# Transposing own projection groups by halves, waiting once for two wide chunks, and repacking SBUF for one more weight slot

## What was changed

- Own groups other than gate, up and down: ScalarE copies only partitions 0 to 63 of the bank to `accs`, VectorE adds partitions 64 to 127 to it (scaled where the copy was), and TensorE transposes the 64x128 blocks instead of multiplying 128x128 blocks by `two`. These are 17 groups (q, yr, or, oa, xq, xo) of 4 blocks each. Gate, up and down stay as they were.
- A wide group's two chunks that stand next to each other are waited for once, for both low parts, ahead of the first.
- Memory is laid out anew: `barred` takes the place of `valid` (and is made later), `sums` and the squares share space with other tiles, the working tiles start at 140.875 KB. There are 11 slots from the start instead of 10, and one more than before in every later part except between the keys' transposes of the cross-attention and its scores, since R13 opens later.
- The first keys' squares, norm and transposes come 7 chunks later (KEY_LAG 4 to 11), GpSimd folds the recurrent branch's squares ahead of the second bias read, and `cols` is loaded behind the first weight load.

```diff
-KEY_LAG = [4, 2]
+KEY_LAG = [11, 2]
...
-PLACES = {**{f"R{n}": 64 + 8 * n for n in range(10)}, "R10": 196.875, "R11": 180.75, "R12": 188.75, "R13": 144, "R14": 204.875, "R15": 212.875,
-          "W0": 16, "W1": 24, **{f"X{n}": 32 + 8 * n for n in range(4)}}
-OPENS = {**{f"R{n}": -1 for n in (0, 1, 2, 3, 4, 5, 6, 7, 14, 15)}, "R8": LAST["xr0"] + 4, "R9": LAST["xr0"] + 4,
-         "R10": GATE_C[1] + HALF, "R11": OT_C[1] + 1, "R12": OT_C[1] + 1, "R13": KMT_C + 1,
+WORK = 140.875
+PLACES = {**{f"R{n}": 60.875 + 8 * n for n in range(10)}, "R10": WORK + 56.875, "R11": WORK + 32.75, "R12": WORK + 40.75,
+          "R13": WORK + 4, "R14": WORK + 64.875, "R15": WORK + 72.875, "R16": WORK + 48.875,
+          "W0": 12.875, "W1": 20.875, **{f"X{n}": 28.875 + 8 * n for n in range(4)}}
+OPENS = {**{f"R{n}": -1 for n in (0, 1, 2, 3, 4, 5, 6, 7, 10, 14, 15)}, "R8": LAST["xr0"] + 4, "R9": LAST["xr0"] + 4,
+         "R16": GATE_C[1] + HALF, "R11": OT_C[1] + 1, "R12": OT_C[1] + 1, "R13": XQ_C + 2,
          **{n: LAST["xv"] for n in ("W0", "W1", "X0", "X1", "X2", "X3")}}
...
+IN_ONE = {}
+for _g in WIDE:
+    for _i in range(0, KC, 2):
+        _c, _d = AT[_g, _i], AT[_g, _i + 1]
+        IN_ONE |= {(_g, _c): 2} if _d == _c + 1 else {(_g, _c): 1, (_g, _d): 1}
...
-            valid, barred, share = sb("valid", [P, S]), sb("barred", [P, S]), sb("share", [P, 2])
+            valid, share = sb("valid", [P, S]), sb("share", [P, 2])
+            barred = valid
             cols, dcol = sb("cols", [P, NCOLS]), sb("dcol", [P, 88])
             ms, rs, ss = sb("ms", [P, NFACT]), sb("rs", [P, NFACT]), sb("ss", [P, NFACT])
             diag, sm = sb("diag", [T, T]), sb("sm", [P, 2, 8])
-            sums = sb("sums", [P, KT * S])
-
...
+        def work(kb, name, shape):
+            return at(WORK + kb, name, shape)
+
+        xo, x2T, tok = work(0, "xo", [P, KD, T]), work(0, "x2T", [P, KD, T]), work(4, "tok", [P, TB, NB])
+        kT, kmT = work(8, "kT", [P, 4, S]), work(8, "kmT", [P, XH, M])
+        bias, vm = work(12, "bias", [P, 4, S]), work(12, "vm", [P, TB, NB])
+        qT, sq = work(16, "qT", [P, H, 2 * T]), work(16, "sq", [P, KD, T])
+        q_sq, y_sum, sums = work(20, "q_sq", [P, 4, 2 * T]), work(20, "y_sum", [P, 2, T]), work(20, "sums", [P, KT * S])
+        qmT, qm_sq = work(20, "qmT", [P, XH, T]), work(21, "qm_sq", [P, XH, T])
+        h_own, xp = work(22, "h_own", [P, RT, T]), work(22, "xp", [P, 2, M])
+        yT, xpT = work(24, "yT", [P, RT, T]), work(24, "xpT", [P, 2, TB, 2 * T])
+        tok_sq = work(22, "tok_sq", [P, TB, NB])
+        onehot, bias_row, rel = work(26, "onehot", [NBUCK, ROW]), work(27.25, "bias_row", [H, ROW]), work(28.5, "rel", [NBUCK, H])
...
-            sp.dma_start(cols[:, :], A["cols"]).then_inc(cols_in, 16)
...
-                    if slot == "R10":
+                    if slot == "R16":
...
                     if slot == "R13":
 
-                        b, r = AUX[("kmt", 1)]
+                        b, r = AUX[("xs",)]
...
+                if c == 0:
+                    sp.dma_start(cols[:, :], A["cols"]).then_inc(cols_in, 16)
...
-            powers("k0")
+            powers("k0", "k1")
+            pool.wait_ge(y_squared, 1)
+            fold(y_sq, RT, y_sum, y_summed)
+            powers("r")
 
             b, r = AUX[("qk", 1)]
             pool.wait_ge(aux_free[b], r + 1)
             read_bias(1)
-            powers("k1")
-            pool.wait_ge(y_squared, 1)
-            fold(y_sq, RT, y_sum, y_summed)
-            powers("r", "o0", "q1")
+            powers("o0", "q1")
...
-                if g == "xk":
-                    pe.wait_ge(mem_lo, KT * (i + 1))
+                if g == "xk" and (g, c) in IN_ONE:
+                    pe.wait_ge(mem_lo, KT * (i + IN_ONE[g, c]))
...
             def ready(g, i, c, k):
 
-                if c in BY_TILE or k == 0:
-                    n = k + 1 if c in BY_TILE else KT
-                    if g == "xr0":
-                        pe.wait_ge(x_lo, KT * i + n)
-                    pe.wait_ge(lo_ready, KT * WIDE_AT[c] + n)
+                if c in BY_TILE:
+                    pe.wait_ge(x_lo, KT * i + k + 1)
+                    pe.wait_ge(lo_ready, KT * WIDE_AT[c] + k + 1)
+                elif k == 0 and g == "xr0":
+                    pe.wait_ge(x_lo, KT * (i + 1))
+                    pe.wait_ge(lo_ready, KT * (WIDE_AT[c] + 1))
+                elif k == 0 and (g, c) in IN_ONE:
+
+                    pe.wait_ge(lo_ready, KT * (WIDE_AT[c] + IN_ONE[g, c]))
...
+            def turn_half(to, n):
+
+                for f in range(4):
+                    mm = pe.transpose(to[:, f * T:(f + 1) * T], accs[0:T, n, f * P:(f + 1) * P], ident[0:T, 0:T])
+                return mm
...
-                    mm = turn(to, key[1] if kind == "d" else STAGE.index(g) % 2)
+                    if kind == "d":
+                        mm = turn(to, key[1])
+                    else:
+                        mm = turn_half(to, STAGE.index(g) % 2)
...
+                if g == "k0":
+
+                    act.wait_ge(h_ready, 2)
+                act.activation((tok_sq if g == "xk" else key_sq)[:, :, :], tok[:, :, :], ACT.Square).then_inc(tok_squared, 1)
...
-                act.activation(accs[:, n % 2, :], bank(g)[:, :], ACT.Copy, scale=scale).then_inc(acc_free[BANKS[g][0][0]], 1)
+                act.activation(accs[0:T, n % 2, :], bank(g)[0:T, :], ACT.Copy, scale=scale).then_inc(half_ready, 1)
...
-                if c == 9:
-
-                    dve.wait_ge(small_in, 32)
-                    dve.tensor_scalar(barred[:, :], valid[:, :], MASKED, -MASKED, ALU.mult, ALU.add).then_inc(barred_ready, 1)
...
                 if c in BIASED_C:
+                    if c == BIASED_C[0]:
+
+                        dve.wait_ge(x_masked, 2)
+                        dve.wait_ge(small_in, 32)
+                        dve.tensor_scalar(barred[:, :], valid[:, :], MASKED, -MASKED, ALU.mult, ALU.add).then_inc(barred_ready, 1)
                     dve.wait_ge(bias_in, 32 * (BIASED_C.index(c) + 1))
...
+            def add_half(g, scale):
+
+                n = STAGE.index(g)
+                dve.wait_ge(half_ready, n + 1)
+                b, at = BANKS[g][0][0], accs[0:T, n % 2, :]
+                if scale is None:
+                    dve.tensor_tensor(at, acc[b][T:2 * T, :], at, ALU.add).then_inc(acc_free[b], 1)
+                else:
+                    dve.scalar_tensor_tensor(out=at, in0=acc[b][T:2 * T, :], scalar=scale, in1=at, op0=ALU.mult, op1=ALU.add)\
+                       .then_inc(acc_free[b], 1)
+
+            def own_halves(c):
+                for i in range(2):
+                    if c == LAST[f"q{i}"] + LEAD:
+                        add_half(f"q{i}", dc(C_R2)[0:T])
+                    if c == LAST[f"yr{i}"] + LEAD:
+                        add_half(f"yr{i}", dc(C_R2)[0:T])
+                for j in range(4):
+                    if c == LAST[f"or{j}"] + LEAD:
+                        add_half(f"or{j}", None)
+                    if c == LAST[f"oa{j}"] + LEAD:
+                        add_half(f"oa{j}", None)
+                    if c == X3_C[j] + 1:
+                        add_half(f"xo{j}", None)
+                if c == LAST["xq"] + LEAD:
+                    add_half("xq", factor("x2")[0:T])
```

More of the change, by code:

```diff
@@ L319, in build @@
             diag, sm = sb("diag", [T, T]), sb("sm", [P, 2, 8])
-            sums = sb("sums", [P, KT * S])
-        w_hi = at(16, "w_hi", [P, RING, KT, NB], F32R)
-        xT = at(32, "xT", [P, KD, XW], F32R)
+        w_hi = at(12.875, "w_hi", [P, RING, KT, NB], F32R)
+        xT = at(28.875, "xT", [P, KD, XW], F32R)
         raw = {s: at(kb, f"raw_{s}", [P, 2 * KT, NB]) for s, kb in PLACES.items()}
         w_lo = {s: at(kb, f"w_lo_{s}", [P, 2 * KT, NB], F32R) for s, kb in PLACES.items()}
-        srcT = at(128, "srcT", [P, KD, S])
+        srcT = at(124.875, "srcT", [P, KD, S])
@@ L329, in build @@
         memT = [at(PLACES[s], f"memT{i}", [P, KD // 2, S]) for i, s in enumerate(MEM_SLOT)]
[L332 to L354, removed]
@@ L357, in build @@
-        hT = at(156, "hT", [P, KF, T])
-        gate = at(167.5, "gate", [P, 2, 4 * T])
-        x3_own, y_out = at(170, "x3_own", [P, KO, T]), at(172, "y_out", [P, KO, T])
+        def work(kb, name, shape):
[3 more added lines that the diff above has]
+        bias, vm = work(12, "bias", [P, 4, S]), work(12, "vm", [P, TB, NB])
@@ new lines, in build @@
+        two_w, os_sq = work(26, "two_w", [P, 2, 2, T]), work(27, "os_sq", [P, 2, P])
+        ident_w, xoT, x_sum = work(26, "ident_w", [P, 2, 2 * T]), work(27, "xoT", [P, XH, T]), work(28, "x_sum", [P, 2, T])
+        xrT = [work(28.75, "xrT0", [P, HALF, CONV - 1 + S]), work(32.8125, "xrT1", [P, HALF, CONV - 1 + S])]
+        xc, ga, gx = work(36.875, "xc", [P, HALF, S]), work(40.875, "ga", [P, HALF, S]), work(44.875, "gx", [P, HALF, S])
+        gaw, gxw = work(48.875, "gaw", [P, RT, P]), work(52.875, "gxw", [P, RT, P])
@@ new lines, in build @@
```

(35 more changed lines are left out.)

## The computation

```python
h = rmsnorm(x, attn_norm)
q, k, v, xr, yr = split(h @ w_in)                    # 2048 -> 5 x 1024
o_attn = diff_attention(rms(q), rms(k), v, rel_bias, lam)   # 8 heads, chunk-causal
o_rnn  = rmsnorm(rg_lru(conv(xr)) * gelu(yr), rnn_out_norm)
x = x + concat([subln(o_attn), o_rnn]) @ w_out
x = x + cross_attention(rmsnorm(x), mem)             # xq_w, xk_w, xv_w, xo_w, 256 memory tokens
g, u = split(rmsnorm(x, ffn_norm) @ w_gate_up)       # 2048 -> 2 x 5632
out = x + (silu(g) * u) @ w_down
```

## The kernel as it stood

| | before |
|---|---|
| median of 3 runs | 627.43 us |
| lowest, highest | 627.03, 673.16 us |
| profiled execution | 632.87 us, span of the slowest core 631.0 us |
| spans of the 8 cores | 622.5 to 631.0 us |
| PE, PEld busy | 563.1 us (89%), 299.2 us (47%) |
| DVE, ACT, POOL busy | 172.3 us, 188.1 us, 56.8 us |
| DMA | 198.71 MB, mean 315 GB/s |
| chain that ended last | PE 67%, DMA 29% |

### Profiler output for the unedited kernel

The page is one execution under the profiler, slowest core; times in us unless marked ns, Lnnn a source line. Parts: engine busy times, 40 slices in busy tenths (PEclk is TensorE's granted clock), DMA queues, the critical chain, the costliest instruction groups (busy, mean ns, idle before and its releaser), DMA issues.

```text
span 631.0 us, 6357 instructions; the slowest of 8 cores (622.5 to 631.0 us)
## 1 busy us (share of the span) xinstructions
PE 563.1 (89%) x2530; PEld 299.2 (47%) x2530; DVE 172.3 (27%) x267; ACT 188.1 (30%) x312; POOL 56.8 (9%) x71
## 2 busy tenths in 40 slices
PE   2999999999999999999999999999996776777675
PEld 1776666766666666565743433343431221222121
DVE  2695466485524862134111000000000000000000
ACT  3845684756417662234120100101100000000000
POOL 3030030302301320012002000000000000000000
PEclk9999999999999999999868888888899999999999
DMA  8999999998687899999899999999999999999995
GB/s 242 312 339 339 332 311 333 329 326 263 205 269 246 269 319 316 341 321 333 279 316 335 327 349 342 344 325 324 341 342 339 333 336 334 340 338 338 341 334 196
DMA packets 29093, 198.71 MB, mean 315 GB/s; under 512 B 3288, under 2 KB 4184, under 8 KB 5768
## 3 DMA queue, kind: packets, MB, share of 16 engines
q1 hardware_dynamic: 27792, 195.38, 93.2%
q0 software_dynamic: 752, 2.27, 1.5%
q10 hardware_dynamic: 520, 0.66, 0.3%
HBM read 197.38 MB, written 0.92 MB: 314 GB/s over the span
## 4 chain that ended last, share of the span: by engine, by line
PE 67%; DMA 29%; SPq 1%; ACT 1%; DVE 1%; POOL 1%; issue 1%; DVEq 0%; ACTq 0%
PE acc L678 29%; DMA raw_R<-in_w_gate_up 16%; DMA raw_R<-in_w_down 11%; PE acc L666 10%; PE acc L668 9%; PE acc L667 9%; PE aux L691 3%; DMA raw_R<-in_w_in 2%; PE acc L691 2%; PE aux L702 1%; PE aux L745 1%; PE aux L762 1%; PE aux L770 1%; SPq L495 1%; PE aux L746 1%
## 5 line engine op out<-in xcount | busy, mean ns | idle before, releaser
L678 PE MATMUL acc<-raw_R,x2T 128*64 128x512 f32 x544 | 138.9, 658 | 20.1 <-DMA raw_R<-in_w_gate_up 20.1
L666 PE MATMUL acc<-w_hi,xT 128*128 128x512 f32 x256 | 107.1, 418 | 12.6 <-DVE xT L1188 12.6
L668 PE MATMUL acc<-w_hi,xT 128*128 128x512 f32 x256 | 102.0, 398 | 0.0
L667 PE MATMUL acc<-w_lo_R,xT 128*128 128x512 f32 x256 | 101.9, 398 | 0.0
L1507 DVE TENSOR_TENSOR w_lo_R<-raw_R,w_hi 128x1024 fp32r<-128x1024 f32 x63 | 80.2, 1285 | 77.9 <-ACT w_hi L1163 77.6
L678 PEld LDWEIGHTS acc<-raw_R,x2T 128*64 128x64 f32 x544 | 39.9, 148 | 107.7 <-issue 79.7
L1163 ACT ACTIVATE w_hi<-raw_R 128x1024 fp32r<-128x1024 f32 x63 | 64.5, 1049 | 13.0 <-DMA raw_R<-in_w_in 8.2
L666 PEld LDWEIGHTS acc<-w_hi,xT 128*128 128x128 f32 x256 | 49.2, 192 | 39.4 <-issue 26.7
L1478 DVE TENSOR_TENSOR hT<-gate,acc 128x256 f32<-128x256 f32 x11 | 4.6, 422 | 221.5 <-ACT gate L1137 221.5
L1132 ACT ACTIVATE accs<-acc,rs 128x512 f32<-128x512 f32 x22 | 15.1, 688 | 144.5 <-PE acc L678 144.5
L668 PEld LDWEIGHTS acc<-w_hi,xT 128*128 128x128 f32 x256 | 49.2, 192 | 11.3
(11 more groups left out here) (193 smaller groups left out, 415.6 us busy)
## 6 DMA issues: line engine op xcount, KB each, us to landing
raw_R<-in_w_gate_up SPq DMA_DIRECT2D x64, 1024.0 KB, 32.5
raw_R<-in_w_in SPq DMA_DIRECT2D x39, 1024.0 KB, 22.9
raw_R<-in_w_out SPq DMA_DIRECT2D x16, 1024.0 KB, 7.3
raw_X<-in_w_gate_up SPq DMA_DIRECT2D x16, 1024.0 KB, 32.3
raw_R<-in_w_down SPq DMA_DIRECT2D x15, 1024.0 KB, 33.6
raw_W<-in_w_gate_up SPq DMA_DIRECT2D x8, 1024.0 KB, 31.2
raw_R<-in_xk_w SPq DMA_DIRECT2D x4, 1024.0 KB, 6.3
raw_R<-in_xv_w SPq DMA_DIRECT2D x4, 1024.0 KB, 10.8
```

What stands on the lines that cost most here:

```text
L666: pe.matmul(to, x_h, hi[:, k, :], start=first, stop=False)
L667: pe.matmul(to, x_h, lo[:, k, :], start=False, stop=False)
L668: mm = pe.matmul(to, x_l, hi[:, k, :], start=False, stop=last)
L678: mm = pe.matmul(bank(g)[k * T:(k + 1) * T, :], stationary(g, tiles[n]), raw_of(c)[:, k, :], start=i == 0, stop=n >= len(tiles) - KT)
```

## On the chip

New time over old: 1.0269, so slower.

| | before | after |
|---|---|---|
| median of 4 runs | 627.61 us | 644.38 us |
| profiled execution, span of the slowest core | 632.87, 631.0 us | 644.63, 642.8 us |
| ratio after to before | | 1.0269, 95% interval 1.0249 to 1.0289 |
| PE, DVE, ACT busy | 563.1, 172.3, 188.1 us | 542.7, 181.7, 186.3 us |

The kernel is 16.8 us slower.

A forecast was written before the change was run, and what follows sets the result against it. TensorE was taken as the limit until about 340 us, the DMA from 380 us on, ending with the last load. Gains of 10 + 1.5 + 3.1 + 0.5 less 3 made 12 us, hence 615.5 us, range 608 to 623.

The forecast's parts named there:

- the one wait for two chunks: At TensorE's wide chunks: half the waits gone, a gain of about 1.5 us.
- The late keys: First keys seven chunks later: ScalarE's copy of the second keys waits, costing 3 us of TensorE idle, once.
- The transposes: 68 blocks of the 17 groups transposed on TensorE: 10 us of its work gone, nearly all before 320 us.
- the DMA's gaps before 340 us: In the DMA queue: gaps larger than the summed gain, so the gain can be passed on.
- VectorE would find room for the additions: On VectorE: its 17 additions find room, as it is busy 26.9 us of 40.
- The slot: One more MB loaded ahead when the DMA becomes the limit: 1.05 MB at 337 GB/s, a gain of 3.1 us.
- The strongest way to the other side: Denser TensorE at 0.81 clock from 200 us: 23 us cost, about 640 us; over 2% slower had chance 0.03.
- The earlier load of weights ahead of `cols`: At the first weight load, put ahead of cols: a gain of about 0.5 us.

The follow-up runs named there:

- the halves alone: The kernel before with only the own groups' halves added on VectorE and transposed on TensorE: 628.68 us, ratio 0.9937 to the kernel before.

## Review

### Why the prediction was wrong

A gain of 12 us (615.5 us, range 608 to 623) was forecast, and the kernel became 16.8 us slower.

**The main cause: the one wait for two chunks.** The change makes TensorE wait once for the low parts of both chunks of a pair, ahead of the first. This was entered as a gain of 1.5 us, and it costs 15 to 17 us. Put alone into the kernel before, it made the ratio 1.0233 (1.0203 to 1.0264); taken out of the changed kernel, it brought the ratio from 1.0269 to 0.9994. With only the pairs of the second value group (v1) waited for chunk by chunk, the changed kernel had 1.0151 (1.0124 to 1.0177), so these pairs cost about 1.2% and all others about 1.6%. The traces show how. In the kernel before, VectorE makes the two low parts of a pair with other work between them, and TensorE starts the first chunk long before the second is ready. VectorE, then TensorE, before:

```profile
202.49 1.23 DVE L1507 TENSOR_TENSOR w_lo_R<-raw_R,w_hi 128x1024 fp32r<-128x1024 f32 x1 [2.13 <-ACT w_hi L1163]
...
205.25 0.86 DVE L1367 SCALAR_TENSOR_TENSOR lg<-aux,rs,bias 128x256 f32<-128x256 f32 x2
...
207.87 1.21 DVE L1507 TENSOR_TENSOR w_lo_R<-raw_R,w_hi 128x1024 fp32r<-128x1024 f32 x1
```
```profile
206.49 1.10 PE L770 MATMUL aux<-two_w,lg 128*128 128x64 f32 x8
207.41 0.48 PE L666 MATMUL acc<-w_hi,xT 128*128 128x512 f32 x1
```

After, VectorE does the same list in the same time, 10.6 us later:

```profile
213.06 1.23 DVE L1560 TENSOR_TENSOR w_lo_R<-raw_R,w_hi 128x1024 fp32r<-128x1024 f32 x1 [2.15 <-ACT w_hi L1188]
...
215.83 0.86 DVE L1420 SCALAR_TENSOR_TENSOR lg<-aux,rs,bias 128x256 f32<-128x256 f32 x2
...
218.45 1.22 DVE L1560 TENSOR_TENSOR w_lo_R<-raw_R,w_hi 128x1024 fp32r<-128x1024 f32 x1
```
```profile
216.75 1.10 PE L792 MATMUL aux<-two_w,lg 128*128 128x64 f32 x8
219.72 0.50 PE L680 MATMUL acc<-w_hi,xT 128*128 128x512 f32 x1 [1.87 <-DVE w_lo_R L1560]
220.06 0.39 PE L681 MATMUL acc<-w_lo_R,xT 128*128 128x512 f32 x1
220.29 0.39 PE L682 MATMUL acc<-w_hi,xT 128*128 128x512 f32 x1
...
220.80 0.63 PE L681 MATMUL acc<-w_lo_R,xT 128*128 128x512 f32 x1
221.23 0.63 PE L682 MATMUL acc<-w_hi,xT 128*128 128x512 f32 x1
```

Before, the first chunk starts at 207.41 us, while its partner's low part is only being written (207.87 to 209.08). After, TensorE is done with its small step at 217.85 and sits idle 1.87 us until 219.72, though the first low part has been there since 214.3. Then a second price follows: the products start 0.23 us apart, and from 220.80 us 0.43 us apart until 224.2 us. About 1 us behind the end of the gap the granted clock fell to the lower of its levels, 1.2 GHz instead of 2.4 (a mean of 0.52 at 220.8 to 224.2 us). The Trainium skill, TensorE: Matmul & The Clock Gate, Part 1: The HAM clock gate, says that a gate in front of the engine halves its clock or leaves it full, by how busy the engine has lately been. The trace agrees here, with 0.23 and 0.43 us for 512 columns; the 0.81 of cores 4 and 5 of the kernel before, steady from 340 to 450 us, is neither of the two. Eight products at up to 0.2 us more each are 1.6 us, nearly as much as the gap itself. With the wait alone in the kernel before, gaps of 9.9 us became a loss of 14.6 us (2.33% of 627.6).

**The forecast gain of the wait did not exist.** This is the step that failed most. It read the 4.3 us by which the first product of a tile took longer than the third (84.6 against 80.3 us) as the price of waiting at each chunk. In the kernel before two wide chunks follow one another at the same 0.23 us from product to product as within a chunk, wait and all (the last product of one starts at 210.03 us, the first of the next at 210.26); the longer first product stands where TensorE comes from an own chunk or a small step (0.48 us at 207.41, 0.39 at 210.26). After, the first product still has 426 ns against 406 for the others, before 418 against 398: the same 20 ns. A wait that is already met costs nothing here, so there was nothing to win, and the forecast put the cost of the joint wait at nothing: it never asked how far ahead the second low part is at each pair.

**The late keys: right in kind, sized too small.** With the first keys 7 chunks later, ScalarE was to hold up TensorE for 3 us, once. With the late keys alone the kernel took 1.31% more (1.0103 to 1.0158), 8.2 us. ScalarE and TensorE after:

```profile
151.71 1.27 ACT L913 ACTIVATE tok<-acc,rs 128x512 f32<-128x512 f32 x2 [12.52 <-PE aux L722]
...
154.38 1.05 ACT L929 ACTIVATE key_sq<-tok 128x1024 f32<-128x1024 f32 x1
...
156.28 1.25 ACT L1008 ACTIVATE kT<-aux,dcol 128x512 f32<-128x512 f32 x2
```
```profile
150.59 1.04 PE L722 MATMUL aux<-ident,tok 128*128 128x128 f32 x8
151.56 1.08 PE L692 MATMUL acc<-raw_R,xo 128*64 128x512 f32 x4
157.01 1.26 PE L711 MATMUL aux<-ident,accs 64*128 64x64 f32 x8 [4.38 <-ACT kT L1008]
```

ScalarE can copy the second keys only behind the first keys' transposes (150.59), and does two conversions, the squares and the recurrent branch's copy before it empties the transposes' banks at 156.28. TensorE's next small step needs such a bank, and it waits 4.38 us. The gap is half as long again as the forecast one. The rest of the 8.2 us is the clock: with the late keys alone it had a mean of 0.74 over the 20 us around the gap, and 0.50 at 157 to 160 us. The forecast had a low clock only as a risk where TensorE is *busier*; here it fell where TensorE had been *idle*.

**The transposes: right for TensorE, half of it lost on the way to the end.** 10 us of TensorE's work were forecast to go, and a step went from 1.00 to 0.46 us, 9 us over 17 steps. With the halves alone the kernel gained 0.63% (0.9916 to 0.9958), 4.0 us. The failed step is that the saving lies nearly all before 320 us, that the DMA's gaps before 340 us are larger than it, and that all of it can therefore be passed on. With the halves alone the DMA has no gap left from 240 us on (share 0.99 at 240 to 290 and 1.00 at 290 to 340), while 9 of the 17 steps stand behind that. Where the DMA has no gap, a shorter step of TensorE only makes it wait longer for data later. How much the later steps still gave, by closing a dip of the DMA at 300 to 320 us (share 0.88 on core 6 before, 1.00 with the halves alone), was not run. That VectorE would find room for the additions was right: no new wait with the halves alone.

**The slot: right, within the noise.** 3.1 us were forecast for one more MB loaded ahead. In the changed kernel with each chunk waited for by itself, taking the slot out moved the ratio from 0.9994 to 1.0042, 3.0 us; the intervals of the two allow 1 to 5 us.

**The sum.** The parts, three of them put alone into the kernel before and the slot taken out of the changed one, give +2.33 + 1.31 - 0.63 - 0.48 = +2.5%, against 2.7% measured for all. Nor is the joint wait the whole miss. Without it the forecast had 10.6 us of gain for all the rest, and the changed kernel without it ran at 0.9994 (0.9979 to 1.0009), 0.4 us of gain. The strongest way to the other side was stated as the 0.81 clock from 200 us on because TensorE is denser. That clock had been read off core 5; on six of the eight cores the mean was 0.99 or 1.00 at 290 to 450 us, and with the change the slowest core had 1.00 there. The low clock that did come, from 157 us in stretches, was half, and stood behind gaps. The earlier load of weights ahead of `cols`, the per-column constants, was not tried by itself, nor was the new memory layout.

### What to carry to other kernels

A wait that is always met when it is reached costs nothing, so joining two into one saves nothing, and it asks for the later of two things at the time of the earlier one: look in the trace at when the second is ready, at each place. On an engine that is the limit, price a gap as the gap plus the slow stretch behind it: here a loss of 14.6 us for 9.9 us of gaps with the joint wait alone, 8.2 us for 4.4 us with the late keys alone. And a shorter step ahead of a full DMA queue gains no more than the gaps that the queue still has: look where its last gap is.

### What the runs showed of the hardware

- Short gaps of TensorE were followed by half its clock. Behind 1.87 us of idle time the products of 512 columns went from 0.23 to 0.43 us apart for some 3.4 us; behind a gap of 0.94 us at 202 us they did so from 203.6 to 207.0 us. The kernel before has the same small steps at these places with no gap, and its clock stays at 1.00. Length alone does not decide it: behind gaps of 2.29, 1.12 and 0.79 us, which ended at 38.2, 128.9 and 137.3 us, the products stayed 0.23 us apart. In front of the gaps of 0.94 and 1.87 us TensorE had just done a small step (64 columns or fewer) as well as products of an own chunk, in front of these three only wide products or products of an own chunk; no run tells whether that is the reason.
- Four transposes of 64x128 take 0.46 us on TensorE, four f32 products of 128x128 with 64 columns 1.00 us: one record of 223 ns each against two of about 275 ns that overlap.
